# Order of evictions and weight splits in units with riders, the places of eight riders, and thirteen landing places for the first weights

## What was changed

- In a unit with a rider, ScalarE and VectorE prepare one chunk less ahead of the evictions, and that chunk behind them (and behind ScalarE's copy of the rider's result).
- The eight riders sit on other units: none is on the second z unit of branch 0, in which the attention's tail lies, and one is on the second z unit of branch 2.
- The first 13 chunks have landing places of their own: the 5 raw slots and the 8 places of WH and WL, which are not yet in use. The first 5 chunks are issued ahead of x instead of the first 2.
- The small loads of the rope tables and masks, which waited for TensorE to have read modulation chunk 10, wait for the split of the second chunk of `w_in`, and the tables come first among them; VectorE waits for the tables in `mla_norm` instead of in `small`.
- In the first four modulation units the result of one unit is selected inside the next, and one chunk instead of two is prepared ahead of the first h.
- The norm of the kv part of the first MLA unit comes ahead of the q unit, and its transposes inside that unit.
- At the end of a layer ScalarE loads the square root's table before the first tile and splits the next chunk after the last tile's squares.
- In the attention of branch 0 the split in the middle of the loop goes one chunk further.

```diff
         gemm("mla_c", ("kvc", l), ALL_TILES, ("h", l), w_in, D, OFF_KV, KVR + ROT, off=QR)
+        steps.append(("mla_norm", l, "kv", ALL_TILES))
+        steps.append(("turn_c", l, "kv", ALL_TILES))
+        gemm("mla_c", ("qc", l), qt, ("h", l), w_in, D, OFF_QC, QR, off=0)
         if l == 0:
             steps.append(("small",))
-        steps.append(("mla_norm", l, "kv", ALL_TILES))
-        gemm("mla_c", ("qc", l), qt, ("h", l), w_in, D, OFF_QC, QR, off=0)
-        steps.append(("turn_c", l, "kv", ALL_TILES))
...
-            riders = {("z", 0, 0): (0, 4), ("gm", 0, 0): (0, 5), ("t", 0, 0): (1, 0), ("t", 0, 1): (1, 1),
-                      ("z", 1, 1): (1, 2), ("gm", 1, 0): (1, 3), ("t", 1, 0): (1, 4),
-                      ("t", 1, 1): (1, 5)} if l == 0 else {}
+            riders = {("gm", 0, 0): (0, 4), ("t", 0, 0): (0, 5), ("t", 0, 1): (1, 0), ("z", 1, 1): (1, 1),
+                      ("gm", 1, 0): (1, 2), ("t", 1, 0): (1, 3), ("t", 1, 1): (1, 4),
+                      ("z", 2, 1): (1, 5)} if l == 0 else {}
...
+        WH_AT = top[0]
         WH = place("w_high_part", [P, PART_SLOTS, KT, 512], F32R)
         WL = place("w_low_part", [P, PART_SLOTS, KT, 512], F32R)
+        MORE = place("w_raw_more", [P, 2 * PART_SLOTS, KT, 512], at=WH_AT)
...
+        extra = RAW_SLOTS + 2 * PART_SLOTS
+        def landing(c):
+            if c < RAW_SLOTS:
+                return RAW[:, c], (S.sem(f"w_landed{c}"), 16)
+            if c < extra:
+                return MORE[:, c - RAW_SLOTS], (S.sem(f"more_landed{c - RAW_SLOTS}"), 16)
+            n = (c - extra) % RAW_SLOTS
+            return RAW[:, n], (S.sem(f"w_landed{n}"), 16 * ((c - extra) // RAW_SLOTS + 2))
...
             def weights(c):
-                if c >= RAW_SLOTS:
-
-                    free = "w_low" if c - RAW_SLOTS in part_of else "w_used"
-                    sp.wait_ge(*S.at(free, c - RAW_SLOTS))
+                if c >= extra:
+                    before = c - RAW_SLOTS if c >= extra + RAW_SLOTS else c - extra
+                    sp.wait_ge(*S.at("w_low" if before in part_of else "w_used", before))
...
-            for c in range(2):
+            for c in range(RAW_SLOTS):
                 weights(c)
...
-            pool.wait_ge(*S.at("w_used", 10))
...
+            pool.wait_ge(*S.at("w_low", to_split[1]))
...
+                        if n == 1 and j:
+                            select(l, j - 1, "wide")
                         ride(u, n, "wide")
...
             def turn_c(l, part, tiles):
-                once(S.at("c_normed", (l, part)))
-                for k in C_PIECES[part]:
-                    turn(("turn", "c", l, k), [(MC[:, t, P * k:P * k + P], P * t) for t in tiles], "turn4")
+                turn_late(3 if part == "kv" else 0,
+                          [(("turn", "c", l, k), [(MC[:, t, P * k:P * k + P], P * t) for t in tiles], "turn4",
+                            [("c_normed", (l, part))]) for k in C_PIECES[part]])
...
                     if u.key == ("mod", 0, 3):
-                        prepare(2)
+                        prepare(1)
                     return
-                prepare(u.plast + PART_SLOTS)
+                prepare(u.plast + (3 if u.rider else PART_SLOTS))
                 for n, t in enumerate(u.tiles):
                     take_out(u, t)
...
                 if u.rider:
                     take_modulation(u.rider.key)
+                    prepare(u.plast + PART_SLOTS)
...
-                        if j == 1 and t == u.tiles[-1]:
-                            prepare(u.plast + PART_SLOTS + 1)
+                        if j == 1 and t == u.tiles[0]:
                             load_table(ACT.Sqrt)
...
                         if j == 1 and t == u.tiles[-1]:
                             last.then_inc(*S.up("squares", 1 if l == 0 else "final"))
+                            prepare(u.plast + PART_SLOTS + 1)
...
-                        prepare(by_key[("z", l, r, 0 if r else 1)].pfirst + PART_SLOTS - (r == 0))
+                        prepare(by_key[("z", l, r, 0 if r else 1)].pfirst + PART_SLOTS)
...
-                prepare(u.plast + PART_SLOTS)
+                prepare(u.plast + (3 if u.rider else PART_SLOTS))
                 for n, t in enumerate(u.tiles):
                     take_out(u, t)
...
+                if u.rider:
+                    prepare(u.plast + PART_SLOTS)
```

More of the change, by code:

```diff
@@ L236, in finish @@
             gemm("z", ("z", l, r, 1), qt, ("h", l), w_in, D, OFF_Z + D * r + 512, 512, j=1, l=l, r=r,
-                 tail=None if r else (l, r, qt), rider=riders.get(("z", r, 1 if r else 0)))
+                 tail=None if r else (l, r, qt), rider=riders.get(("z", r, 1)))
             for j in range(2):
@@ L652, in weights @@
             def weights(c):
-                if c >= RAW_SLOTS:
-                    free = "w_low" if c - RAW_SLOTS in part_of else "w_used"
-                    sp.wait_ge(*S.at(free, c - RAW_SLOTS))
+                if c >= extra:
+                    before = c - RAW_SLOTS if c >= extra + RAW_SLOTS else c - extra
+                    sp.wait_ge(*S.at("w_low" if before in part_of else "w_used", before))
                 _, _, kt, _, width = chunks[c]
-                sp.dma_start(RAW[:, c % RAW_SLOTS, 0:kt, 0:width],
-                             chunk_src(c)).then_inc(S.sem(f"w_landed{c % RAW_SLOTS}"), 16)
+                raw, (landed, _) = landing(c)
+                sp.dma_start(raw[:, 0:kt, 0:width], chunk_src(c)).then_inc(landed, 16)
             rows("c_ctx", dram["c_ctx"].rearrange("(k p) -> k p", p=P), 0, KD, 2)
@@ L669, in _ @@
                 sp.dma_start(X[:, t, :], x[0, P * (t % 2):P * (t % 2) + P, :]).then_inc(S.sem(f"x{t}_landed"), 16)
-            for c in range(2, len(chunks)):
+            for c in range(RAW_SLOTS, len(chunks)):
                 weights(c)
@@ L710, in _ @@
             load(SMASK[:, :, :], dram["k_swa_mask"].rearrange("t p f -> p t f"), "tables_landed")
+            for l in range(2):
+                for n, name in enumerate(("diff_lq1", "diff_lk1", "diff_lq2", "diff_lk2")):
+                    load(LAMV[:, l, n, :], dram[name][l:l + 1, :].to_broadcast([P, 64]), "small_landed")
+                load(SINK[:, l, :], dram["swa_sink"][l:l + 1, :].to_broadcast([P, SH]), "small_landed")
             for t in ALL_TILES:
@@ L795, in gemm @@
                 if u.kind == "mod":
+                    l, j = u.key[1:]
                     for n in range(len(u.chunks)):
@@ L845, in ride @@
                 c = u.at[n]
-                slot, k0 = c % RAW_SLOTS, u.chunks[n][1]
-                pe.wait_ge(S.sem(f"w_landed{slot}"), 16 * (c // RAW_SLOTS + 1))
+                k0 = u.chunks[n][1]
+                raw, landed = landing(c)
+                pe.wait_ge(*landed)
                 once(left_ready(u.left, k0))
@@ L858, in ride @@
                         mm = pe.matmul(banks[b][a:a + 2, 0:256], COND[:, k0 + kk, :],
-                                       RAW[:, slot, kk, 256 * half:256 * half + 256], start=(n == 0), stop=last)
+                                       raw[:, kk, 256 * half:256 * half + 256], start=(n == 0), stop=last)
                 if last:
@@ L889, in modulation, with select @@
             def modulation(l, j):
+                if l or j > 2:
+                    select(l, j, "wide" if (l, j) == (0, 3) else "turn")
+            def select(l, j, pool):
                 once(S.emptied((("mod", l, j), 0)))
                 once(S.at("selection"))
-                b = take("wide" if l == 0 and j < 4 else "turn", ("turn", "mod", l, j))
+                b = take(pool, ("turn", "mod", l, j))
                 for f in range(4):
@@ L1193, in prepare @@
                     _, _, kt, _, width = chunks[c]
[L1194 to L1197, removed]
+                    raw, landed = landing(c)
+                    act.wait_ge(*landed)
+                    act.wait_ge(*S.at("w_used", to_split[n - PART_SLOTS] if n >= PART_SLOTS else RAW_SLOTS + n))
+                    nc.scalar.activation(WH[:, n % PART_SLOTS, 0:kt, 0:width], raw[:, 0:kt, 0:width],
                                          ACT.Copy).then_inc(*S.up("w_high", c))
@@ L1457, in turn_c @@
             def turn_c(l, part, tiles):
+                if part == "kv":
+                    prepare(by_key[("qc", l)].plast + 1)
                 for k in C_PIECES[part]:
@@ L1674, in prepare @@
                     dve.wait_ge(*S.at("w_high", c))
-                    s, r = prepared[0] % PART_SLOTS, c % RAW_SLOTS
-                    v.tensor_tensor(WL[:, s, 0:kt, 0:width], RAW[:, r, 0:kt, 0:width],
+                    s = prepared[0] % PART_SLOTS
+                    raw, _ = landing(c)
+                    if prepared[0] < PART_SLOTS:
+                        dve.wait_ge(*S.at("w_used", RAW_SLOTS + PART_SLOTS + prepared[0]))
+                    v.tensor_tensor(WL[:, s, 0:kt, 0:width], raw[:, 0:kt, 0:width],
```

(3 more changed lines are left out.)

## What the kernel has to compute

```python
def hybrid_layer(x, ctx, mod_lat, mod_ctx, ...):
    shift, scale, gate = jnp.split(mod_lat[:, None, :], 3, axis=-1)
    shift_c, scale_c, gate_c = jnp.split(mod_ctx, 3, axis=-1)
    h_lat = rms_norm(x, norm_g) * (1.0 + scale) + shift
    h_ctx = rms_norm(ctx, norm_g) * (1.0 + scale_c) + shift_c
    ... = split_cols(h_lat @ w_in)          # 512 rows x 1024 @ 1024 x 11424
    ...                                     # attention of three branches
    x = x + gate * merge_branches((ya_l, yb_l, yc_l), z_l, gm_l, w_branch, w_out)

def merge_branches(ys, z, gm, w_branch, w_out):
    for r, y in enumerate(ys):
        terms.append(jax.nn.sigmoid(gr) * ((y * jax.nn.silu(zr)) @ w_branch[r]))
    return (terms[0] + terms[1] + terms[2]) @ w_out

# per layer l:
    mod_lat = silu_c @ w_mod[l] + b_mod[l]      # w_mod: 2 x 1024 x 3072
    mod_ctx = silu_cc @ w_mod[l] + b_mod[l]
```

## Baseline

| | us |
|---|---|
| median of 3 runs | 2535.37 (2531.55 to 2535.8) |
| profiled execution, its own time | 2533.31 |
| its span | 2531.5 |
| PE busy | 2434.8 (96%) |
| DVE busy | 1440.0 (57%) |
| ACT busy | 1198.2 (47%) |
| mean granted TensorE clock | 0.987 of full speed |

### Profiler output for the unedited kernel

The page is one execution under the profiler, slowest core; times in us unless marked ns, Lnnn a source line. Parts: engine busy times, 40 slices in busy tenths (PEclk is TensorE's granted clock), DMA queues, the critical chain, the costliest instruction groups (busy, mean ns, idle before and its releaser), DMA issues.

```text
span 2531.5 us, 33710 instructions
## 1 busy us (share of the span) xinstructions
PE 2434.8 (96%) x12949; PEld 2017.0 (80%) x12949; DVE 1440.0 (57%) x2461; ACT 1198.2 (47%) x2288; POOL 28.9 (1%) x54
## 2 busy tenths in 40 slices
PE   6998899998899999999999999999999998999999
PEld 4976778776788888787887888878888887888887
DVE  3562235584346834556646667665669846556565
ACT  4651223562225623375426545555556655554643
POOL 2000000000000000000000000000000000000000
PEclk8999999999999999999999999999999999999999
DMA  7303352213332122232631440556555561655554
GB/s 247 87 18 104 129 166 85 66 43 125 117 117 68 33 93 84 69 94 85 190 100 50 138 154 26 182 184 184 168 165 190 184 191 43 204 175 175 186 170 135
DMA packets 164768, 317.89 MB, mean 126 GB/s; under 512 B 10455, under 2 KB 22609, under 8 KB 164097
## 3 DMA queue, kind: packets, MB, share of 16 engines
q1 hardware_dynamic: 161552, 303.67, 38.1%
q0 software_dynamic: 3056, 12.06, 1.6%
HBM read 312.55 MB, written 3.15 MB: 125 GB/s over the span
## 4 chain that ended last, share of the span: by engine, by line
PE 88%; DVE 6%; ACT 2%; DMA 2%; issue 2%; SPq 0%; DVEq 0%; ACTq 0%
PE bank L829 24%; PE bank L831 24%; PE bank L830 24%; PE bank L873 6%; PE bank L994 5%; DVE neg_max L2083 2%; PE bank L956 1%; PE bank L858 1%; PE bank L967 1%; DVE w_low_part L1676 1%; DMA w_raw<-in_w_in_dram 1%; DMA w_raw<-in_w_mod_dram 1%; PE bank L1055 1%; ACT w_high_part L1197 0%; PE bank L973 0%
## 5 line engine op out<-in xcount | busy, mean ns | idle before, releaser
L1676 DVE TENSOR_TENSOR w_low_part<-w_raw,w_high_part 128x1024 fp32r<-128x1024 f32 (+3 forms) x544 | 637.1, 1186 | 631.4 <-ACT w_high_part L1197 628.7
L1197 ACT ACTIVATE w_high_part<-w_raw 128x1024 fp32r<-128x1024 f32 (+3 forms) x544 | 552.6, 1031 | 752.0 <-PE bank L831 571.0
L829 PE MATMUL bank<-w_high_part,h_high 128*128 128x512 f32 (+3 forms) x2128 | 822.4, 386 | 23.7 <-DVE stage L1762 14.3
L831 PE MATMUL bank<-w_high_part,h_low 128*128 128x512 f32 (+3 forms) x2128 | 810.7, 381 | 0.0
L830 PE MATMUL bank<-w_low_part,h_high 128*128 128x512 f32 (+3 forms) x2128 | 810.1, 381 | 0.0
L829 PEld LDWEIGHTS bank<-w_high_part,h_high 128*128 128x128 f32 x2128 | 403.3, 190 | 104.9 <-issue 19.3
L831 PEld LDWEIGHTS bank<-w_high_part,h_low 128*128 128x128 f32 x2128 | 402.9, 189 | 75.5
L830 PEld LDWEIGHTS bank<-w_low_part,h_high 128*128 128x128 f32 x2128 | 403.7, 190 | 71.4 <-issue 0.2
L1502 ACT ACTIVATE stage<-bank,neg_max 128x512 f32<-128x512 f32 (+1 forms) x240 | 147.2, 616 | 131.1 <-DVE neg_max L2083 73.4
L994 PE MATMUL bank<-v,probs_turned 128*128 128x128 f32 x1280 | 174.0, 276 | 2.1 <-DVE y L2135 2.1
L873 PE MATMUL bank<-ident,stage 128*128 128x128 f32 (+1 forms) x1112 | 167.3, 278 | 8.8 <-ACT probs_turned L1622 2.4
(11 more groups left out here) (294 smaller groups left out, 2413.4 us busy)
## 6 DMA issues: line engine op xcount, KB each, us to landing
w_raw<-in_w_in_dram SPq DMA_DIRECT2D x160, 512.0 KB, 3.5
w_raw<-in_a_w_in_dram SPq DMA_DIRECT2D x96, 512.0 KB, 4.1
w_raw<-in_b_w_in_dram SPq DMA_DIRECT2D x80, 512.0 KB, 4.5
w_raw<-in_w_mod_dram SPq DMA_DIRECT2D x48, 512.0 KB, 4.8
w_raw<-in_w_branch_dram SPq DMA_DIRECT2D x48, 512.0 KB, 3.9
w_raw<-in_a_w_out_dram SPq DMA_DIRECT2D x32, 512.0 KB, 4.6
w_raw<-in_c_w_in_dram SPq DMA_DIRECT2D x32, 512.0 KB, 4.1
w_raw<-in_w_out_dram SPq DMA_DIRECT2D x16, 512.0 KB, 3.7
```

The costliest lines, as they stand in the source:

```text
L829: pe.matmul(o, high, wh, start=(k == 0), stop=False)
L831: mm = pe.matmul(o, low, wh, start=False, stop=(k == u.kt - 1))
L1197: nc.scalar.activation(WH[:, n % PART_SLOTS, 0:kt, 0:width], RAW[:, c % RAW_SLOTS, 0:kt, 0:width], ACT.Copy).then_inc(*S.up("w_high", c))
L1676: v.tensor_tensor(WL[:, s, 0:kt, 0:width], RAW[:, r, 0:kt, 0:width], WH[:, s, 0:kt, 0:width].bitcast(F32), ALU.subtract).then_inc(*S.up("w ...
```

## On the chip

Faster: a run takes 1.4% less time than it did.

| | before | changed |
|---|---|---|
| median, us | 2533.46 (2530.22 to 2535.8, 4 runs) | 2498.84 (2496.67 to 2499.85, 4 runs) |
| span of the profiled execution, us | 2531.5 | 2494.9 |
| PE busy, us | 2434.8 | 2422.2 |
| mean granted clock | 0.987 | 0.997 |

The ratio is 0.9863, with a 95% interval of 0.9846 to 0.988: 34.6 us faster. 2491 us was forecast, with a range of 2481 to 2504. The profiled execution of the changed kernel (2496.67 us) is the fastest of its four, and its span is 36.6 us under that of before, so that the two profiles show about 2 us more than the medians.

What follows compares the result with a forecast made beforehand. TensorE, busy for 96% of the span, was taken to bound the kernel, so only waits and half-clock stretches could be won. 25 + 10.5 + 6 + 1.5 + 1 = 44 us gave 2491 us, range 2481 to 2504.

Steps and rivals of the forecast that it cites:

- The four waits for evictions: Where units with riders follow each other: evictions ahead of the third chunk's split cut 28.0 us of TensorE waits, winning 25 us.
- The half clock behind these waits: TensorE restarts at half clock behind each long eviction wait, losing 2.6 us of work; four times that wins 10.5 us.
- the end of layer 0: TensorE waits 6.1 us for x_normed, with a table load and a split ahead of the last squares; 1 us won.
- The start: Ahead of the first h: small loads out of the way, earlier chunks and an earlier select bring it forward about 6 us.
- The norms of the first MLA projections: In the first MLA projections: norms moved ahead win perhaps 1.5 us.
- The strongest way to slower: Delayed splits come too late; TensorE waits for w_low in all eight host units at half clock: about 2545 us, slower 0.02.

## Looking back

### Why the prediction was right on the main cause and too high on the rest

The main cause of the measured 34.6 us is the place of one weight split. Where two units with riders follow each other, the third chunk of the next unit takes the raw slot of the last rider chunk, which is free only when TensorE has ended the unit. Before the change ScalarE and VectorE split that chunk ahead of the unit's evictions, and the next unit waits for a bank from these evictions: the engines that were to empty the banks waited for a transfer that only started when TensorE stood still. In the kernel before this took four waits of 6.8 to 7.5 us, 28.0 us together; in the changed kernel three waits of 1.2 to 1.5 us are left, 4.0 us together. With only this split moved behind the evictions the kernel before took 2496.9 us instead of 2533.5; with only this taken out of the change it took 2518.2 us instead of 2498.8. The Trainium skill, page "PSUM — Partial Sum Buffer", section "Engine vs sequencer instructions", says that the queues of ScalarE and VectorE are strict FIFO; by that rule a finished bank can't pass a split that waits, and the trace agrees: in the kernel before, ScalarE sat idle for 4.95 us ahead of the split at 602.55 us and evicted at 603.51.

In the points below, the first score is the first score matmul of branch 0's attention, a point that every kernel passes (at 123.33 us before, at 125.69 in the changed kernel). Point by point:

- **The four waits for evictions, forecast 25 us, measured 24.0 us.** About 1 us was forecast to stay at each of the three pairs of units with riders that are left; 1.5, 1.3 and 1.2 us stayed. The reason given holds too: the split of the second chunk still comes ahead of the evictions. In the changed kernel VectorE runs it at 576.25 us, and the first bank is emptied by 578.1:

```profile
576.25 1.23 DVE L1702 TENSOR_TENSOR w_low_part<-w_raw,w_high_part 128x1024 fp32r<-128x1024 f32 x1 [5.69 <-ACT w_high_part L1217]
577.40 0.68 DVE L1790 TENSOR_TENSOR stage<-stage,bank 128x512 f32<-128x512 f32 x1
```

- **The half clock behind these waits, forecast 10.5 us (four times 2.6), measured about 8.** With only the split moved in the kernel before, the stretches behind the four waits got shorter by 2.6, 2.2, 1.2 and 1.9 us beside the waits themselves, 7.8 us together. The first is the size that was read from the rows; behind the third there are short gaps for banks in place of the lower clock. The mechanism is right, and the term was some 2.7 us too large.

- **The stretch from the first score to the end won more than was forecast for it:** 39.0 us, against 36.5 (25, 10.5 and 1 for the end of layer 0). Beside the 24.0 us of waits, 3.4 us are waits that no step of the prediction names: 2.1 us in branch 0's attention tail, where the rider is gone, 0.7 us for `a_ws_turned` at the end of layer 1, and 1.2 us for `c_low` in layer 1, where the norm now comes earlier and 0.6 us of waiting for `w_low_part` took its place. All three are as short in the changed kernel with the old order of the split; which edit ended each was not tried alone. Another 2.9 us are luck of the execution: behind the wait for `a_ws_turned` the profiled execution of before ran at a mean clock of 0.78 and 0.88 over two stretches of ten microseconds, and that of the kernel with only the split moved, with the same wait, at 1.00. The last 8.7 us are near the 7.8 us of the point above.

- **The start, forecast 6 us, missed.** The first matmul of h came 1.45 us earlier (44.61 to 43.16 us) in the profiled execution, and 4.3 us earlier (40.31 us) in the profiled executions of two kernels that differ from the changed one only behind that point. The step that failed is that earlier chunks only help. Five instead of two chunks ahead of x delayed x; ScalarE's norm of x, which stands ahead of the copy of the first modulation result, ended 4.2 us later (22.97 instead of 18.78 us). The select of that result now stands inside the second modulation unit, so that TensorE waited 9.5 us for the copy and had all the other chunks still to read when they had landed. With two chunks ahead of x instead of five, and all else as changed, the wait was 0.5 us and h began at 38.32 us, 6.3 us before that of the kernel before. The forecast of 6 us was what the start could give, not what this order of transfers gives.

- **The norms of the first MLA projections, forecast 1.5 us won, cost instead.** From the first matmul of h to the first score the kernel before took 78.7 us and the changed one 82.5 us. The `c_low` wait of 1.2 us did go, but the step that makes the small vectors, with two table loads, came to stand between the q unit and the next evictions, which the prediction did not look at: TensorE waited 4.4 us there and ran at a mean clock of 0.91 over the 20 us from 80 to 100 us. The Trainium skill, page "ScalarE: Activation LUTs", section "What ACT_TABLE_LOAD costs", gives about 1283 ns for a load; the trace agrees, with 1.28 us each. With the step ahead of the q unit the wait was 2.3 us and the first score came 2.3 us earlier. So about half of the wait is that step. Ahead of the same evictions there still stand the other table load (1.28 us) and the norm of the q part (2.9 us); that they are the other half was not tried.

- **The end of layer 0, forecast 1 us, gave nothing** (TensorE waited 6.15 us for `x_normed` before, 6.20 after). ScalarE's table load did leave the path, but VectorE kept its order: its split comes ahead of the statistics, and it needs ScalarE's split, which now stands behind the squares. In the changed kernel, VectorE:

```profile
1042.15 0.69 DVE L1835 TENSOR_TENSOR x<-x,rope_tmp 128x512 f32<-128x512 f32 x1
1044.27 0.76 DVE L1702 TENSOR_TENSOR w_low_part<-w_raw,w_high_part 128x576 fp32r<-128x576 f32 x1 [1.43 <-ACT w_high_part L1217]
1044.95 0.16 DVE L1957 TENSOR_TENSOR stats<-stats 128x4 f32<-128x4 f32 x1
```

From the last update of x to x_normed it takes 2.95 us, and took 2.89 before. The prediction followed the ScalarE half of the pair and not the VectorE half. That a VectorE split behind the statistics would win the microsecond was not tried.

Together: ahead of the first score 7.5 us were forecast as won and 2.4 us were lost, 9.9 us short; behind it the gain is 2.5 us over the forecast. That makes the difference between the 44 us forecast and the 36.6 us of the two spans. So the forecast time is as near as it is in part by luck: terms that no step named, and a clock that had fallen in the profile of before, stand against the misses at the start and at the norms. The strongest way to slower, that the delayed split comes too late, did not occur: waits for `w_low_part` are 4.5 us over the whole span, each at most 0.8 us, and were 3.9 us before.

### What to carry to other kernels

When an engine both prepares the next unit and empties the banks of this one, look at what each preparation waits for: one that waits for a buffer which only the end of the current unit frees must stand behind the evictions, or TensorE stops for a transfer, a split and an eviction in a row. Count such a wait with the half-clock stretch behind it, here 1.2 to 2.6 us on top of 7. A step that is moved off one path stands ahead of something else on the same engine, and where two engines do halves of a step, both orders have to change: here a transfer order, a step with table loads and a half-moved split took back what the start, the norms and the end of the layer could have won.

### What the runs showed of the hardware that was not expected

In the first 40 us the same matmuls run at two rates although the granted clock in the records is 1.00 in both cases. The changed kernel (granted clock 1.00 from 20 to 40 us):

```profile
30.39 2.74 PE L873 MATMUL bank<-w_raw_more,cond 128*2 128x256 f32 x24
33.06 2.55 PE L888 MATMUL bank<-ident,x_normed 128*128 128x128 f32 x16
```

The changed kernel with the old order of the split, whose instructions up to there are the same (granted clock 1.00 from 20 to 35 us):

```profile
29.38 1.48 PE L873 MATMUL bank<-w_raw_more,cond 128*2 128x256 f32 x24
30.79 1.97 PE L888 MATMUL bank<-ident,x_normed 128*128 128x128 f32 x16
```

The first took 2.9 us longer to its first matmul of h (43.16 against 40.31 us). It was 0.4 us behind at 25 us already, as its waits ahead of that were longer; for the other 2.4 us the profile shows no wait. In all six profiled executions the eight matmuls of a modulation chunk take 1.03 us at first and 0.61 us later; what differs is when that changes. Starts of otherwise equal executions differ by as much, so differences of 2 to 3 us in the total are better read from a later common point than from the median. What sets the moment is open.

The clock behind a short wait can also differ between executions with the same work. Two waits show it, TensorE's for `a_ws_turned` at the end of layer 1 and one of 2.10 us for `y` in branch 0's attention tail. Behind the first, the kernel before (2.97 us) had a mean clock of 0.78 and 0.88 over two stretches of ten microseconds, and the kernel with only the split moved (2.98 us) stayed at 1.00. With a wait of 2.3 us the changed kernel and the one with the old order of the split stayed at 1.00, and the two others went down, to 0.95 and 0.88 and to 0.92 and 0.91. Around and behind the second wait the kernel before stayed at 1.00 and the one with only the split moved had 0.95 and 0.88. So a few microseconds between two profiles can be such a difference and nothing that an edit did.
